# A hybrid decoder layer on eight cores: the last attention unit and the gate products, with two gate slots loaded sooner and two scans and their products inside the unit

## The chip, the cores and the metric

One Trainium2 chip, all 8 cores. Each core owns 128 of the 1024 rows of the output and streams all the weights from HBM itself; the cores don't talk to each other. The metric is the device time in microseconds of the slowest core, and the numbers of runs are medians.

## The reference, cut to what is computed

```python
def rmsnorm(x, g):
    return x * rsqrt(mean(x * x, -1) + EPS) * g

h = concatenate([meta, x])                       # 16 + 1024 rows of 1024
hn = rmsnorm(h, norm_mix_g)
qa, ka, va, qb, kb, vb, ga, gb = split(hn @ w_in)   # 8 x 1024 columns
qa, ka = rope(qa), rope(ka)
# branch A, 8 heads: difference of two softmaxes of 64 columns each
p = softmax(where(causal, qa @ ka.T / 8, -inf))
oa = (p[0] - lam * p[1]) @ va
# branch B, 16 heads: stick breaking
z = qb @ kb.T / 8
log_1m = where(strict, log_sigmoid(-z), 0)
excl = cumsum(log_1m, reverse=True) without its own term
ob = where(strict, exp(log_sigmoid(z) + excl), 0) @ vb
merged = sigmoid(ga) * (rmsnorm(oa, subln_g) * 0.8 @ w_out_a) + sigmoid(gb) * (ob @ w_out_b)
h = h + merged @ w_out
h = h + square(relu(rmsnorm(h, norm_mlp_g) @ w_up)) @ w_down
out = rmsnorm(h, norm_final_g)[16:]
```

All products keep float32 accuracy by splitting each operand into a high and a low float32r part and adding three products (low x high, high x low, high x high).

## The kernel before

**Stages.** `stage_attend` normalizes and transposes the rows, then runs eight attention units (`UNITS`). Unit u makes queries, keys and values of one head pair of each branch (16 products, `P_Q`, `P_KA`, `P_KB`, `P_V`), scores "A0", "A1", "B0", "B1" against all 1040 keys, turns them into weights in the buffers `att`, transposes these in groups of three tiles (`turn`) and multiplies them with the values (`weigh`, which the tables call "values"). Then come 16 **gate slots** (`gate_slot`): four slots make one of four 512-column products for the gates. `stage_finish` is the rest: 44 **row slots** of 1 MB of weights for `w_out_b`, `w_out_a`, `w_out`, `w_up` and `w_down`, of which the first eight are loaded before it begins.

**Weights.** A unit slot or gate slot is 512 KB. SyncE loads it into raw memory (`load_w`), ScalarE copies out the high part (`split`, L714), VectorE subtracts to get the low part (`split`, L1015), and TensorE waits for the count of low parts, `w_lo_done`. In this text slot G0 is `FIRST_GATE`, G1 the next, up to G15, and R0 to R43 are the row slots. The gate slots cycle through five raw places: three of `w_raw`, then `rope`, then `mask`, which the units no longer need by then. G0 to G2 are loaded by the units' own loop. G3 goes to `rope` and G4 to `mask`. Slot n from G5 on goes where slot n-5 was, and its load waits until that one is split.

**Order.** Every engine runs a written order. On SyncE it is: G3; R0, R2, R3 (R0 waits for the scores A1, R2 and R3 for values product 4); G4 (waits until all scores are masked, since it overwrites the mask); R1, R4, R5; G5 to G15; R6, R7; and then, behind `gate_done`, R8 and on. All go down one queue.

In the unit's second half (`values_phase`) the engines do: VectorE masks the scores (`add_mask`), takes the row maximum (`row_max`), mixes the two softmaxes (`mix`: 1/sum, coefficient, and one pass over 1040 columns, L1093 to L1097), and runs the running product of branch B (`scan`, L1105); ScalarE does `exp` and two sigmoids per B head (`sigmoids`, L798, L800); the product of scan and sigmoid (`take`, L404) runs on GpSimd. `rows_high` and `rows_low` (L838, L1123) split R0 and R1. Between all these stand the copies of value products out of their banks (`values_high` L772, `values_low` L1056) and of transposed weights (`turned_high` L785, `turned_low` L1065).

TensorE's order in the gates is the table `GATE_ITEMS`: behind gate slot n it does the items listed for n, the transposes and value products that are left of the last unit. So `("values", "B0", 1)` behind slot 4 waits until group 1 of head B0 has been transposed and its low part taken, and both engines make that low part behind the splits that stand before it in their own order:

```python
for n in range(N_SLOTS - FIRST_GATE):
    for kind, what, group in GATE_ITEMS.get(n, []):
        if kind == "turn":
            turned_high(w, what, group)
    split(first + n + RING)
```

Thus the copy for an item behind slot n stands behind the split of slot n+3. `RING` is 4, the number of split slots that are held.

Of the kernel before, what the change touches and what calls it, by code (L numbers as in the profile page):

```python
# [80 lines left out]

GATE_ITEMS = {
# [3 lines left out]
}  # L86
LAST_VALUES = 13


FIRST_PRODUCTS = [P_V, P_V + 1, P_V + 2, P_KA, P_KB, P_V + 3, P_KA + 1, P_KB + 1, P_Q, P_KA + 2, P_KB + 2, *range(P_V + 4, PRODUCTS)]  # L90
# [170 lines left out]
def stage_attend(nc, block, s, ps, a, hn_hi, hn_lo, outs, o_ssum, o_gain, tables_at, k_all, att, x_rows, minus_half, ident, rows, q_early, q_first):  # L261
# [145 lines left out]
    def _(sp):  # L407
# [69 lines left out]
            sp.dma_start(rows.place(n), rows.weights(n, a)).then_inc(rows.sem(n), 16)  # L477
        
        load_w(FIRST_GATE + 3)
        sp.wait_ge(scored, 3 * (len(HEADS) * (UNITS - 1) + 2))  # L480
        load_row_slot(0)
        for n in EARLY_ROWS[0]:
# [3 lines left out]
        load_row_slot(1)  # L486
        for n in EARLY_ROWS[1]:
            load_row_slot(n)
        for n in range(FIRST_GATE + 5, N_SLOTS):
            load_w(n)  # L490
        for n in EARLY_ROWS[2]:
            load_row_slot(n)
# [199 lines left out]
    def _(act):  # L692
# [124 lines left out]
        def values_phase(u):  # L817

            exp(u, 1)
            values_high(u, 4)  # L820
            values_high(u, 5)
            sigmoids(u, "B0")
            if u == UNITS - 1:
                rows_high(0)
            values_high(u, 6)
            turned_high(u, "A", 0)
            values_high(u, 7)
            turned_high(u, "A", 1)
            sigmoids(u, "B1")
            values_high(u, 8)  # L830

        def rows_high(n):
# [100 lines left out]
        for u in range(2, UNITS):  # L933
            w, first = u - 1, UNIT_SLOTS * u
            turned_high(w, "A", 2)
            split(first + S_KA)
            split(first + S_KB)
            copy_queries(u)
            turned_high(w, "B0", 0)
            split(first + S_V)  # L940
            copy_keys(u, 0)
            turned_high(w, "B0", 1)
            split(first + S_V + 1)
            copy_keys(u, 1)
            turned_high(u, "q", 0)
            keys_a_high(u, 0)
            turned_high(w, "B0", 2)
            copy_keys(u, 2)
            split(first + UNIT_SLOTS)
            turned_high(w, "B1", 0)  # L950
            keys_a_high(u, 1)
            keys_b_high(u, 0)
            shift_b(w, 0)
            turned_high(w, "B1", 1)
            keys_b_high(u, 1)
            keys_a_high(u, 2)
            keys_b_high(u, 2)
            turned_high(w, "B1", 2)
            split(first + UNIT_SLOTS + 1)
            meta_shift(u)  # L960
            out_part(w)
            shift_b(w, 1)
            values_high(u, 0)
            values_high(u, 1)
            exp(u, 0)
            values_high(u, 2)
            values_high(u, 3)
            out_square(w)
            values_phase(u)

        w, first = UNITS - 1, FIRST_GATE
        turned_high(w, "A", 2)
# [7 lines left out]
            if n == 5:  # L980
                ob_high(0)
            if n == 8:
                shift_b(w, 0)
            if n == 10:
                rows_high(1)
            if n == LAST_VALUES:
                out_part(w)
            if n == LAST_VALUES + 1:
                shift_b(w, 1)
                ob_high(1)  # L990
            if n % GATE_SLOTS == GATE_SLOTS - 1:
                open_gates(n // GATE_SLOTS)
# [3 lines left out]
    def _(dve):  # L996
# [140 lines left out]
        def values_phase(u):  # L1137

            add_mask(u, "A1")
            row_max(u, 1)  # L1140
            values_low(u, 2)
            values_low(u, 3)
            add_mask(u, "B0")
            values_low(u, 4)
            mix(u)
            values_low(u, 5)
            add_mask(u, "B1")
            scan(u, "B0")
            values_low(u, 6)
            turned_low(u, "A", 0)  # L1150
            values_low(u, 7)
            turned_low(u, "A", 1)
            if u == UNITS - 1:
                rows_low(0)
            values_low(u, 8)

        dve.memset(ones[:, :], 1.0).then_inc(zeroed, 1)
# [107 lines left out]
        for u in range(2, UNITS):  # L1265
# [35 lines left out]
            values_low(u, 1)  # L1301
            out_sum(w)
            sum_b(w, 1)
            values_phase(u)

        w, first = UNITS - 1, FIRST_GATE
        turned_low(w, "A", 2)
# [2 lines left out]
        for n in range(N_SLOTS - FIRST_GATE):  # L1310
            if n == 7:
                fold_b(w, 0)
            for kind, what, group in GATE_ITEMS.get(n, []):
                if kind == "turn":
                    turned_low(w, what, group)
            if n == 0:
                scan(w, "B1")
            split(first + n + RING)
            if n == 6:
                ob_low(0)  # L1320
            if n == 8:
                sum_b(w, 0)
            if n == LAST_VALUES:
                fold_b(w, 1)
                out_sum(w)
            if n == LAST_VALUES + 1:
                sum_b(w, 1)
                rows_low(1)
                ob_low(1)

    @block.gpsimd
    def _(pool):
# [23 lines left out]
        for c in range(len(K_CHUNKS)):  # L1356
            times_sin(1, c)
        take(pool, 1, "B0")
        for u in range(2, UNITS + 1):
            if u < UNITS:  # L1360
                rotate_queries(pool, u)
            take(pool, u - 1, "B1")
            if u < UNITS:
                for c in range(len(K_CHUNKS)):
                    times_sin(u, c)
                take(pool, u, "B0")

    return gate_done, gate_copied, masked, o_squared, t_lo_done
# [496 lines left out]
```

## Time and profile before

| | us |
|---|---|
| median of 3 runs | 695.58 |
| lowest and highest run | 694.4, 695.79 |
| the profiled execution, its own time | 695.86 |
| its span, core 1 (the slowest) | 694.0 |
| its shortest core, core 3 | 687.9 |
| TensorE busy | 663.7 (96%) |
| VectorE busy | 503.7 (73%) |
| ScalarE busy | 393.7 (57%) |
| GpSimd busy | 97.0 (14%) |

Times of the trace are microseconds from the start of the span of the core named. In the kernel before, unit 7 (the last) runs from about 460 to 518, the gate slots from 518 to 551.8, and the last stage from there to the end. A busy share is an average over these: TensorE is pipelined and its ends are modelled, so that 96% doesn't say that it is the limit everywhere.

### The profile page before, as it was taken

What the parts mean: (1) busy time and instruction counts of PE and PEld (TensorE: products, weight loads), DVE (VectorE), ACT (ScalarE), POOL (GpSimd) and SP (SyncE); (2) the same over time, 40 slices, a digit from 0 to 9 for tenths busy, and PEclk for the clock granted to TensorE, in tenths of its full rate; (3) what the DMA queues carried; (4) which work ended last, traced back from release to release, by engine and by line L of the source; (5) the groups of instructions that cost most, each with busy time, mean ns of one, the idle gap of its engine ahead of it and who ended that gap; (6) DMA issues with size and microseconds to landing.
All of it is one profiled execution on the core that took longest, in us unless ns stands there. A gap on an engine that the chain in (4) does not pass through costs nothing.

```text
span 694.0 us, 11427 instructions; the slowest of 8 cores (687.9 to 694.0 us)
## 1 busy us (share of the span) xinstructions
PE 663.7 (96%) x4504; PEld 627.2 (90%) x4504; DVE 503.7 (73%) x721; ACT 393.7 (57%) x608; POOL 97.0 (14%) x97
## 2 busy tenths in 40 slices
PE   3999999999999999999999999999997999999985
PEld 2998899999999999999999999999996877788863
DVE  4878787666756776575577667657666899998875
ACT  5664644554555546454554635555565877877663
POOL 2220010033014102401410140041011100000000
PEclk9999999999999999999999999999998999999998
DMA  8852034014302311330241034014289899999991
GB/s 254 270 154 77 23 87 98 31 32 103 111 1 82 103 31 32 87 97 1 56 127 32 8 87 120 1 42 112 92 243 318 256 301 298 321 309 311 313 301 60
DMA packets 41269, 93.38 MB, mean 135 GB/s; under 512 B 4720, under 2 KB 18032, under 8 KB 39680
## 3 DMA queue, kind: packets, MB, share of 16 engines
q1 hardware_dynamic: 41216, 92.65, 45.2%
q8 instruction: 36, 0.59, 0.4%
q14 instruction: 17, 0.14, 0.1%
HBM read 87.85 MB, written 0.52 MB: 127 GB/s over the span
## 4 chain that ended last, share of the span: by engine, by line
PE 68%; issue 20%; DVE 5%; DMA 3%; ACT 1%; POOL 1%; SPq 1%; POOLq 0%; ACTq 0%; DVEq 0%
PE banks L581 8%; PE banks L580 8%; PE banks L582 8%; PE banks L559 8%; PE banks L560 8%; PE banks L561 8%; PE banks L638 3%; PE banks L661 3%; DMA w_raw<-in_w_units 2%; PE banks L619 2%; PE banks L620 2%; PE banks L505 1%; PE banks L577 1%; PE banks L576 1%; PE banks L656 1%
## 5 line engine op out<-in xcount | busy, mean ns | idle before, releaser
L580 PE MATMUL banks<-w_lo,hn_hi 128*128 128x256 f32 (+1 forms) x520 | 147.4, 283 | 0.0
L581 PE MATMUL banks<-w_hi,hn_lo 128*128 128x256 f32 (+1 forms) x520 | 146.9, 283 | 0.0
L582 PE MATMUL banks<-w_hi,hn_hi 128*128 128x256 f32 (+1 forms) x520 | 146.8, 282 | 0.0
L559 PE MATMUL banks<-hn_hi,w_lo 128*128 128x344 f32 (+1 forms) x384 | 125.0, 326 | 1.5 <-DVE w_lo L1015 1.0
L560 PE MATMUL banks<-hn_lo,w_hi 128*128 128x344 f32 (+1 forms) x384 | 123.2, 321 | 0.0
L561 PE MATMUL banks<-hn_hi,w_hi 128*128 128x344 f32 (+1 forms) x384 | 122.9, 320 | 0.0
L582 PEld LDWEIGHTS banks<-w_hi,hn_hi 128*128 128x128 f32 (+1 forms) x520 | 97.6, 188 | 0.5
L580 PEld LDWEIGHTS banks<-w_lo,hn_hi 128*128 128x128 f32 (+1 forms) x520 | 97.3, 187 | 0.5
L581 PEld LDWEIGHTS banks<-w_hi,hn_lo 128*128 128x128 f32 (+1 forms) x520 | 97.3, 187 | 0.5
L1015 DVE TENSOR_TENSOR w_lo<-w_raw,w_hi 128x1024 fp32r<-128x1024 f32 x56 | 69.4, 1242 | 9.2 <-ACT w_hi L714 8.7
L559 PEld LDWEIGHTS banks<-hn_hi,w_lo 128*128 128x128 f32 x384 | 72.3, 188 | 1.9 <-issue 1.2
L560 PEld LDWEIGHTS banks<-hn_lo,w_hi 128*128 128x128 f32 x384 | 72.3, 188 | 0.0
L561 PEld LDWEIGHTS banks<-hn_hi,w_hi 128*128 128x128 f32 x384 | 72.2, 188 | 0.0
L1056 DVE TENSOR_TENSOR v<-banks,v 128x256 fp32r<-128x256 f32 (+1 forms) x65 | 27.2, 418 | 55.6 <-ACT v L772 55.5
L772 ACT ACTIVATE v<-banks 128x256 fp32r<-128x256 f32 (+1 forms) x65 | 24.5, 376 | 69.7 <-PE banks L582 69.6
L404 POOL TENSOR_TENSOR att<-att 128x1039 f32<-128x1039 f32 x14 | 29.2, 2086 | 246.3 <-DVE att L1105 246.3
L714 ACT ACTIVATE w_hi<-w_raw 128x1024 fp32r<-128x1024 f32 x56 | 58.6, 1060 | 8.5 <-DMA w_raw<-in_w_units 7.4
L785 ACT ACTIVATE at<-banks 128x384 fp32r<-128x384 f32 x72 | 35.3, 491 | 39.0 <-PE banks L638 38.8
L1065 DVE TENSOR_TENSOR at<-banks,at 128x384 fp32r<-128x384 f32 x72 | 39.9, 555 | 24.0 <-ACT at L785 23.1
L1658 DVE TENSOR_TENSOR f_lo<-hn_raw,f_hi 128x2048 fp32r<-128x2048 f32 x21 | 48.1, 2289 | 8.0 <-ACT f_hi L1582 7.8
L1582 ACT ACTIVATE f_hi<-hn_raw 128x2048 fp32r<-128x2048 f32 x21 | 40.1, 1917 | 12.1 <-DMA hn_raw<-in_w_rows 8.5
L1105 DVE TENSOR_TENSOR_SCAN att<-att,ones 128x1040 f32<-128x1040 f32 x16 | 37.1, 2320 | 12.5 <-ACT att L800 12.5
(239 smaller groups left out, 1448.9 us busy)
## 6 DMA issues: line engine op xcount, KB each, us to landing
hn_raw<-in_w_rows SPq DMA_DIRECT2D x31, 1024.0 KB, 13.8
w_raw<-in_w_units SPq DMA_DIRECT2D x58, 512.0 KB, 5.5
f_raw<-in_w_rows SPq DMA_DIRECT2D x10, 1024.0 KB, 14.4
att<-in_x SPq DMA_DIRECT2D x6, 512.0 KB, 11.9
rope<-rope SPq DMA_DIRECT2D x64, 43.0 KB, 1.9
first_raw<-in_w_rows SPq DMA_DIRECT2D x2, 1024.0 KB, 8.5
rope<-in_w_units SPq DMA_DIRECT2D x3, 512.0 KB, 5.2
mask<-in_w_units SPq DMA_DIRECT2D x3, 512.0 KB, 8.3
```

Source lines behind the costliest of these rows:

```text
L559: pe.matmul(out, lo(slot, k, P), x_hi, start=(k == 0), stop=False)
L560: pe.matmul(out, hi(slot, k, P), x_lo, start=False, stop=False)
L561: mm = pe.matmul(out, hi(slot, k, P), x_hi, start=False, stop=(k == KT - 1))
L580: pe.matmul(out, x_hi, lo(slot, k % 4, 2 * P), start=(k == 0), stop=False)
L581: pe.matmul(out, x_lo, hi(slot, k % 4, 2 * P), start=False, stop=False)
L582: mm = pe.matmul(out, x_hi, hi(slot, k % 4, 2 * P), start=False, stop=(k == KT - 1))
L714: act.activation(parts(n)[0], raw(n)[0], ACT.Copy).then_inc(w_hi_done, 1)
L1015: dve.tensor_tensor(parts(n)[1], raw(n)[0], parts(n)[0], ALU.subtract).then_inc(w_lo_done, 1)
L1065: dve.tensor_tensor(at[:, ring, 1, :], ps[:, T_BANK, 0:TILE_GROUP * P], at[:, ring, 0, :], ALU.subtract).then_inc(t_lo_done, 1)
L1105: dve.tensor_tensor_scan(r, r, ones[:, 0:1].broadcast_to([P, L]), 1.0, ALU.mult, ALU.mult).then_inc(scanned, 1)
L1582: act.activation(as_in(rows.place(n), high_part(n)), runs_of(rows.place(n)), ACT.Copy).then_inc(w_hi_done, 1)
L1658: dve.tensor_tensor(as_in(rows.place(n), low_part(n)), runs_of(rows.place(n)), as_in(rows.place(n), high_part(n)), ALU.subtract).then_inc( ...
```

## The change

1. SyncE loads G5 and G6 behind G3, ahead of R0; G7 is the first behind R5.
2. For the last unit `values_phase` is replaced by `last_values_phase`. VectorE mixes right behind the masking of B0, splits R0 ahead of the masking of B1, and runs both scans and both products (`take`) in the unit. ScalarE splits R0 ahead of `values_high(4)` and runs all four sigmoids ahead of `values_high(6)`.
3. The scan of B1 leaves the gate loop, and GpSimd makes no product of unit 7.
4. The items of B1 stand one slot earlier from slot 7 on; `LAST_VALUES` is 12.
5. The split of R1 moves: on ScalarE from slot 10 to 9, on VectorE from slot 14 to slot 11.

Of the two functions below with the name `last_values_phase` the first is ScalarE's and the second VectorE's.

```diff
 GATE_ITEMS = {
-    6: [("values", "B0", 2)], 7: [("turn", "B1", 0)], 9: [("values", "B1", 0), ("turn", "B1", 1)],
-    11: [("values", "B1", 1), ("turn", "B1", 2)], 13: [("values", "B1", 2)],
+    6: [("values", "B0", 2), ("turn", "B1", 0)], 8: [("values", "B1", 0), ("turn", "B1", 1)],
+    10: [("values", "B1", 1), ("turn", "B1", 2)], 12: [("values", "B1", 2)],
 }
-LAST_VALUES = 13
+LAST_VALUES = 12
...
         load_w(FIRST_GATE + 3)
+        load_w(FIRST_GATE + 5)
+        load_w(FIRST_GATE + 6)
         sp.wait_ge(scored, 3 * (len(HEADS) * (UNITS - 1) + 2))
         load_row_slot(0)
...
-        for n in range(FIRST_GATE + 5, N_SLOTS):
+        for n in range(FIRST_GATE + 7, N_SLOTS):
             load_w(n)
...
+        def last_values_phase(u):
+            exp(u, 1)
+            rows_high(0)
+            values_high(u, 4)
+            sigmoids(u, "B0")
+            values_high(u, 5)
+            sigmoids(u, "B1")
+            values_high(u, 6)
+            turned_high(u, "A", 0)
+            values_high(u, 7)
+            turned_high(u, "A", 1)
+            values_high(u, 8)
...
-            if n == 10:
+            if n == 9:
                 rows_high(1)
...
+        def last_values_phase(u):
+            add_mask(u, "A1")
+            row_max(u, 1)
+            values_low(u, 2)
+            values_low(u, 3)
+            add_mask(u, "B0")
+            mix(u)
+            values_low(u, 4)
+            rows_low(0)
+            add_mask(u, "B1")
+            values_low(u, 5)
+            scan(u, "B0")
+            take(dve, u, "B0")
+            values_low(u, 6)
+            turned_low(u, "A", 0)
+            scan(u, "B1")
+            values_low(u, 7)
+            turned_low(u, "A", 1)
+            take(dve, u, "B1")
+            values_low(u, 8)
...
-            if n == 0:
-                scan(w, "B1")
             split(first + n + RING)
...
+            if n == LAST_VALUES - 1:
+                rows_low(1)
```

**SyncE, from the end of unit 7 to the gate slots.** Each row is a load, with the count it waits for. Before:

```order
L422 DMA w_raw<-in_w_units 128x1024 [waits w_lo_done] x2
L422 DMA rope<-in_w_units 128x1024 [waits ka_lo_done]
L477 DMA first_raw<-in_w_rows 128x2048 [waits scored]
L477 DMA hn_raw<-in_w_rows 128x4x512 [waits v_done] x2
L422 DMA mask<-in_w_units 128x1024 [waits masked]
L477 DMA first_raw<-in_w_rows 128x2048 [waits scored]
L477 DMA hn_raw<-in_w_rows 128x4x512 [waits v_done] x2
L422 DMA w_raw<-in_w_units 128x1024 [waits w_lo_done] x3
```

The rows are G1 and G2, G3, R0, R2 and R3, G4, R1, R4 and R5, and G5 to G7. With the change:

```order
L422 DMA rope<-in_w_units 128x1024 [waits ka_lo_done]
L422 DMA w_raw<-in_w_units 128x1024 [waits w_lo_done] x2
L477 DMA first_raw<-in_w_rows 128x2048 [waits scored]
L477 DMA hn_raw<-in_w_rows 128x4x512 [waits v_done] x2
L422 DMA mask<-in_w_units 128x1024 [waits masked]
L477 DMA first_raw<-in_w_rows 128x2048 [waits scored]
L477 DMA hn_raw<-in_w_rows 128x4x512 [waits v_done] x2
L422 DMA w_raw<-in_w_units 128x1024 [waits w_lo_done]
```

G5 and G6 have moved ahead of R0, and only G7 is left in the last row.

**VectorE, second half of unit 7.** Before, from the low part of values product 4:

```order
L1056 TENSOR_TENSOR v<-banks,v 128x4x64
L1093 RECIPROCAL z_inv<-z_sum 128x2
L1095 TENSOR_SCALAR z_coef<-z_inv,z_sum,neg_lam 128x1
L1097 SCALAR_TENSOR_TENSOR att<-att,z_coef 128x1040
L1056 TENSOR_TENSOR v<-banks,v 128x4x64
L1081 SCALAR_TENSOR_TENSOR att<-banks,mask 128x352
L1081 SCALAR_TENSOR_TENSOR att<-banks,mask 128x344 x2
L1105 SCALAR_TENSOR_TENSOR att<-att,ones 128x1040
L1056 TENSOR_TENSOR v<-banks,v 128x4x64
L1065 TENSOR_TENSOR at<-banks,at 128x384
```

With the change, from the same place in the work (the mix):

```order
L1113 SCALAR_TENSOR_TENSOR att<-att,z_coef 128x1040
L1072 TENSOR_TENSOR v<-banks,v 128x4x64
L1139 TENSOR_TENSOR k_stack<-first_raw,table_high 128x2048
L1097 SCALAR_TENSOR_TENSOR att<-banks,mask 128x352
L1097 SCALAR_TENSOR_TENSOR att<-banks,mask 128x344 x2
L1072 TENSOR_TENSOR v<-banks,v 128x4x64
L1121 SCALAR_TENSOR_TENSOR att<-att,ones 128x1040
L404 TENSOR_TENSOR att<-att 128x1039
L1072 TENSOR_TENSOR v<-banks,v 128x4x64
L1081 TENSOR_TENSOR at<-banks,at 128x384
L1121 SCALAR_TENSOR_TENSOR att<-att,ones 128x1040
```

The mix stands ahead of values product 4, the split of R0 ahead of the masking of B1, and each scan (L1121) is followed by its product (L404), the first one at once, the second two copies later.

**VectorE, from the end of unit 7 into the gates.** Before:

```order
L1065 TENSOR_TENSOR at<-banks,at 128x384
L1015 TENSOR_TENSOR w_lo<-w_raw,w_hi 128x1024
L1015 TENSOR_TENSOR w_lo<-rope,w_hi 128x1024
L1065 TENSOR_TENSOR at<-banks,at 128x384
L1105 SCALAR_TENSOR_TENSOR att<-att,ones 128x1040
L1015 TENSOR_TENSOR w_lo<-mask,w_hi 128x1024
L1015 TENSOR_TENSOR w_lo<-w_raw,w_hi 128x1024
L1065 TENSOR_TENSOR at<-banks,at 128x384
```

With the change:

```order
L1081 TENSOR_TENSOR at<-banks,at 128x384
L1031 TENSOR_TENSOR w_lo<-w_raw,w_hi 128x1024
L1031 TENSOR_TENSOR w_lo<-rope,w_hi 128x1024
L1081 TENSOR_TENSOR at<-banks,at 128x384
L1031 TENSOR_TENSOR w_lo<-mask,w_hi 128x1024
L1031 TENSOR_TENSOR w_lo<-w_raw,w_hi 128x1024
L1081 TENSOR_TENSOR at<-banks,at 128x384
```

The rows are the low part of A's last group, the splits of G2 and G3, B0's first group, (before: the scan of B1,) the splits of G4 and G5, and B0's second group. The scan is gone from between them.

## Rows read from the trace of the kernel before

**Rows 1.** Chain of waits, core 1, 510 to 552: start, us, what
```profile
511.06 16.72 DMA w_raw<-in_w_units
527.80 1.06 ACT w_hi L714
...
530.12 0.48 DVE at L1065
...
533.57 0.43 PE banks L546
...
537.28 0.23 PE banks L546
```

**Rows 2.** Windows, core 1: busy of PE, PEld, DVE, ACT, POOL, PEclk, DMA share, GB/s
```profile
502.00:504.00 2.00, 2.00 (x19) 2.00 (x18) 0.08 (x1) 0.39 (x1) 0.00 (x0) 1.00 0.00 0
530.00:535.00 5.00, 4.36 (x13) 3.76 (x14) 3.63 (x6) 3.82 (x6) 0.00 (x0) 0.50 1.07 344
511.00:551.00 40.00, 36.41 (x198) 31.33 (x197) 30.34 (x36) 26.65 (x38) 4.94 (x2) 0.91 1.00 310
552.00:553.00 1.00, 1.00 (x6) 0.79 (x5) 1.00 (x1) 1.00 (x4) 0.26 (x1) 1.00 0.00 0
554.00:674.00 120.00, 115.47 (x524) 92.54 (x523) 107.81 (x77) 88.07 (x69) 1.26 (x1) 1.00 1.00 308
```

**Rows 3.** Timeline of SyncE's loads, core 1: start, us, line, target, count
```profile
485.82 0.33 SPq L422 DMA_DIRECT2D rope<-in_w_units  x1
494.02 0.33 SPq L477 DMA_DIRECT2D first_raw<-in_w_rows  x1
503.50 1.32 SPq L477 DMA_DIRECT2D hn_raw<-in_w_rows  x2
511.06 9.77 SPq L422 DMA_DIRECT2D w_raw<-in_w_units  x3
551.76 0.81 SPq L1476 DMA_DIRECT2D f_raw<-in_w_rows  x2
```

**Rows 4.** Timeline of TensorE, core 1; in brackets the idle before, and its end
```profile
514.53 0.49 PE L638 MATMUL banks<-ident,att 128*128 128x128 f32 x3
530.64 1.01 PE L661 MATMUL banks<-at,v 128*128 128x256 f32 x3 [3.46 <-DVE at L1065]
```

**Rows 5.** Timeline of VectorE, core 1
```profile
488.92 1.23 DVE L1015 TENSOR_TENSOR w_lo<-w_raw,w_hi 128x1024 fp32r<-128x1024 f32 x1
...
503.92 0.42 DVE L1056 TENSOR_TENSOR v<-banks,v 128x256 fp32r<-128x256 f32 x1 [2.10 <-ACT v L772]
504.77 1.30 DVE L1097 SCALAR_TENSOR_TENSOR att<-att,z_coef 128x1040 f32<-128x1040 f32 x1
510.26 2.33 DVE L1105 TENSOR_TENSOR_SCAN att<-att,ones 128x1040 f32<-128x1040 f32 x1 [1.79 <-ACT att L800]
515.14 0.42 DVE L1056 TENSOR_TENSOR v<-banks,v 128x256 fp32r<-128x256 f32 x1 [1.78 <-ACT v L772]
516.05 2.28 DVE L1123 TENSOR_TENSOR k_stack<-first_raw,table_high 128x2048 fp32r<-128x2048 f32 x1
```

**Rows 6.** Timeline of ScalarE, core 1
```profile
503.51 0.39 ACT L772 ACTIVATE v<-banks 128x256 fp32r<-128x256 f32 x1 [1.98 <-PE banks L582]
506.75 1.28 ACT L798 ACT_TABLE_LOAD   x1
510.14 1.90 ACT L838 ACTIVATE table_high<-first_raw 128x2048 fp32r<-128x2048 f32 x1
```

**Rows 7.** Line 404, the products on VectorE: durations min/median/max ns
```profile
L404 DVE TENSOR_TENSOR att<-att x2: 1232/1233/1234, 86.6 to 94.4; 128x1039 f32<-128x1039 f32 x2
```

**Rows 8.** Windows of core 3, columns as in rows 2
```profile
525.00:530.00 5.00, 3.28 (x17) 2.48 (x16) 3.15 (x4) 3.91 (x5) 1.46 (x1) 1.00 1.03 351
```

**Rows 9.** Timeline of SyncE: core 3, then core 1's last row
```profile
548.43 0.81 SPq L1476 DMA_DIRECT2D f_raw<-in_w_rows  x2
683.49 0.83 SPq L1498 DMA_DIRECT2D out_rows<-f_merged  x2
...
689.63 0.83 SPq L1498 DMA_DIRECT2D out_rows<-f_merged  x2
```

More of the change, by code:

```diff
@@ L822, in values_phase @@
             sigmoids(u, "B0")
-            if u == UNITS - 1:
-                rows_high(0)
             values_high(u, 6)
@@ L968, in _ @@
             out_square(w)
-            values_phase(u)
+            if u < UNITS - 1:
+                values_phase(u)
+        last_values_phase(UNITS - 1)
         w, first = UNITS - 1, FIRST_GATE
@@ L1152, in values_phase @@
             turned_low(u, "A", 1)
-            if u == UNITS - 1:
-                rows_low(0)
+            values_low(u, 8)
[18 more added lines that the diff above has]
+            take(dve, u, "B1")
             values_low(u, 8)
@@ L1303, in _ @@
             sum_b(w, 1)
-            values_phase(u)
+            if u < UNITS - 1:
+                values_phase(u)
+        last_values_phase(UNITS - 1)
         w, first = UNITS - 1, FIRST_GATE
@@ L1327, in _ @@
                 sum_b(w, 1)
-                rows_low(1)
                 ob_low(1)
@@ L1358, in _ @@
         take(pool, 1, "B0")
-        for u in range(2, UNITS + 1):
-            if u < UNITS:
-                rotate_queries(pool, u)
+        for u in range(2, UNITS):
+            rotate_queries(pool, u)
             take(pool, u - 1, "B1")
-            if u < UNITS:
-                for c in range(len(K_CHUNKS)):
-                    times_sin(u, c)
+            for c in range(len(K_CHUNKS)):
+                times_sin(u, c)
+            if u < UNITS - 1:
                 take(pool, u, "B0")
```

## The prediction

> **What bounds the kernel now.** I read the chain of waits first, then windows of the stretch where it leaves TensorE, then the timelines of each engine there. Up to 510 the chain is nothing but matmuls. Then it leaves TensorE for a load: the one of G5, 16.72 us from issue to landing at 527.8 [rows 1]. ScalarE's split of G5 stands ahead of the copy for the item behind slot 4, so TensorE sits idle for 3.46 us, from 527.18 to 530.64 [rows 4]. After that its granted clock is 0.50, the lower of its two levels (1.2 GHz), and a gate matmul takes 0.43 us instead of 0.23 [rows 1, 2]. The last gate slot ends at 551.76, where SyncE is released to load R8 [rows 3].
>
> The reader should see why that load is late. SyncE's queue holds nothing to move at 502 to 504 (0 GB/s) [rows 2], and between 485.82 and 503.50 it issues only G3 and R0 [rows 3]. Then R2, R3, G4, R1, R4, R5, 5.5 MB of weights, go ahead of G5 in the one line, and from 511 to 551 the transfer engines are full, at 310 GB/s. So they are from 554 to 674, at 308 GB/s [rows 2]. Both TensorE and the stream of weights are near their limit at the end, and a gain has to hold for both.
>
> **The loads.** G5 needs the place of G0 and G6 that of G1. G1's low part is made from 488.92 on, 1.23 us [rows 5], and G0's long before, so both loads are issued by about 490.2, 3.8 us before R0, behind them on SyncE's queue, may go at 494.02 [rows 3]. They have 1.05 MB to move, 3.4 us at 310 GB/s, in a stretch with none. R0's delay I take as 0; if it came 3.4 us later it would land at about 503 instead of before 502 [rows 2], and only ScalarE's split of R0 waits for it. Bounds 0 and 1.5 us.
>
> G7 takes G5's position behind R5. It may be issued only when G2 is split, about 520.5 (the end of the 9.77 us in which SyncE issues three loads [rows 3]), while the 5.5 MB ahead of it still move. The bytes ahead of it are those that were ahead of G5, so it lands at 527.8 as G5 did.
>
> **TensorE in the gates.** Removed: the 3.46 us of waiting. Also the slow clock. From 530.64 to 537.28 TensorE did slots 5 and 6 (12 matmuls) and three groups of transposes or value products. At full clock the matmuls take 12 x 0.23 = 2.76. From 537.28 to 551.76, at full clock, it did nine slots (54 x 0.23 = 12.42) and six such groups, which leaves (14.48 - 12.42)/6 = 0.34 for a group. So the 6.64 us would be 2.76 + 1.02 = 3.8: another 2.8 us. Together 6.3, and gates without any wait would end at 545.5.
>
> Added: the wait for G7. Its split stands ahead of the copy for the item behind slot 6. From landing to item the chain took 527.80 to 530.64 [rows 1, 4], and takes that again. TensorE comes to this item at 527.18 + 2 x 0.34 + 2 x 1.38 = 530.6. So it waits nothing, to within 0.1. Behind it a slot takes 14.48/9 = 1.61 us and a load of 0.52 MB 1.69 us at 310 GB/s, 1.52 at the 344 of [rows 2]: the same pace, with ScalarE and VectorE in between, and VectorE has R1's split (2.28 [rows 5]) inside the gates now. What this leaves I bound by 0 from below and by core 3 from above: there G5 landed earlier, the clock stayed at 1.00 though TensorE was busy only 3.28 of 5.00 us [rows 8], and the gates ended at 548.43 [rows 9], 2.9 above 545.5. I take 1.2, nearer to 0, since there G5 and G6 were still late and here they are not. The gates then end at 546.7: **-5.1**.
>
> **The unit's second half.** VectorE gets 2.33 (scan B1) and 2 x 1.23 (products [rows 7]) more, 4.8 us, and loses 2.28 to nobody: R0's split only moves. What covers it are its idle times: 2.10 ahead of the copy of product 4, 1.79 ahead of the scan, 1.78 ahead of the copy of product 7 [rows 5], 5.7 in all. The order decides whether they can be used. ScalarE is free from 501.5 (503.51 less 1.98 idle [rows 6]), splits R0 in 1.90, and copies product 4 on time. The sigmoids of B0 (table load 1.28 at 506.75 [rows 6], end 510.2) start behind that copy at 503.9 instead, and end at 507.4. VectorE is free of the masking of B0 at 501.8 (503.92 less 2.10), and both exponentials are there at 501.5; the mix, 1.73 from the end of a copy at 504.34 to 506.07 [rows 5], is done by 503.6. Then it copies product 4 (0.4), splits R0, 504.3 to 506.6, and masks B1 as its scores come, until 508.5 at the latest, as now (510.26 less 1.79). Copy of product 5, scan and product of B0 run from 508.5 to 512.4; the copies of product 6 (0.4) and of A's group 0 (0.5 [rows 1]) end near 513.4, and TensorE transposes next at 514.53 [rows 4]: **0**. Scan B1 ends at 515.7, product 7's copy, which comes at 515.14 now, and A's group 1 at 516.7, the second product at 517.9. The split of R0 (516.05 to 518.33 [rows 5]) is gone from there, so that G2 and G3 are split no later than now. If the cover is gone, the first thing late is A's group 0, and behind it TensorE. On GpSimd nothing waits. The scan out of slot 0 makes VectorE 2.3 us earlier for G4 and G5, which nothing needs before 525: 0.
>
> **The last stage.** From R8's issue to the output's it took 137.87 us on core 1 and 135.06 on core 3 [rows 3, 9]. TensorE's work shifts by 5.1. So does R8's issue, but the stream has R6 and R7 to finish: it is 1.05 MB shorter and ends them 3.4 us sooner, near 547.8, and the hole at 552 to 553 (0 GB/s [rows 2]) closes to about 1 us. The stream's restart thus moves by 4.8 to 5.1; I charge **+0.2**.
>
> **Sum.** -5.1 + 0.2 = -4.9. Against the profiled execution's own 695.86 (span 694.0 on core 1) that is 690.96; the median of the runs is 0.28 lower, so 690.7.
>
> **The rivals.** *The stream is the only bound.* It is full for 160 of the last 180 us [rows 2]. Then the end moves by the bytes taken out of it, 3.4 us, whatever TensorE does: 692.2. Against it: core 3 reached its gates' end 3.3 us before core 1 and its output 6.1 before, with the same bytes [rows 3, 9]. The Trainium skill says in "SBUF — State Buffer", section "A bandwidth-pool intuition that's wrong", that HBM is almost always the end-to-end bottleneck; by that rule this rival is the case, and the trace agrees for the stream's share but not for cores 1 and 3.
>
> *The wait moves whole.* If G7 lands 3.5 us later than I say, 3.46 and the 2.8 of clock come back behind slot 6, and the time is 695.6, no change. For it: G7 is issued 9.4 us later than G5 was. Against: the line ahead of it is not empty then.
>
> *Slower: VectorE becomes late in the unit.* If its idle times can't be used, since each copy still waits for its matmul, A's group 0 comes up to 4.8 us late; TensorE waits in the transposes at 514.53, and its clock falls as it did behind 530.64, 2.8 more. That is 7.6 against 5.1 gained: +2.5, 698.1. It decides from a wait of about 2.3 us with the fall, or 5.1 without. Against it stands the timeline above, with 1.1 us to spare at A's group 0; group 1, needed near 517, is the weakest place.
>
> *It doesn't do what it says*: the two loads still wait for places until 503; no change, 695.6. What speaks against it is the split of G1 at 488.92 [rows 5].
>
> **How the numbers follow.** A measurement tells 0.2% (1.4 us) from no change. Forecast, a gain of 3.8 to 6.3 us: 0.66. Stream: 0.14. Some smaller gain, 1.4 to 3 us, from waits that add up behind slot 6: 0.05. Moved whole or without effect: 0.08. Slower: 0.07. Faster 0.85, same 0.08, slower 0.07. The range runs from 688.9 (no wait at all in the gates, 6.3, and 0.4 for the copies inside the unit that come sooner) to 693.8 (the stream's 692.2 with R0's 1.5 us on top), and leaves out no change and slower.
>
> **What would show it.** Right: G5 and G6 in transfer by 495; no idle of TensorE over 1 us between 510 and 546 and a granted clock of 1.00 there; the scan of B0 before 509.5; R8's issue at 546 to 547.5 on core 1; from there 135 to 138 us to the output. Wrong: ScalarE waiting past 528.5 for G7, a gap ahead of the transposes at 514.5, or an end of the gates at 546.7 with a last stage over 138 us, which would be the stream.

## The result, and the profile after

| | before | after |
|---|---|---|
| median, 22 runs each | 694.81 | 693.82 |
| the profiled execution's own time | 695.86 | 693.6 |
| its span, slowest core | 694.0 (core 1) | 691.7 (core 2) |
| its shortest core | 687.9 | 687.0 |
| TensorE, VectorE busy | 663.7, 503.7 | 662.5, 505.4 |
| GpSimd busy | 97.0 | 91.8 |

Two of the 22 runs of before and six of those after were in a slower state (705 us and more); medians in this document are of all runs, ratios and their intervals of the others alone. The ratio to before is 0.998, interval 0.9971 to 0.9988: a gain of 1.4 us (0.8 to 2.0). 4.9 was forecast, and 693.82 lies at the upper edge of the range, just outside (by 0.02; the 692.2 and 1.5 that the edge was made of add up to 693.7). The two profiled executions lie 2.3 us apart and the medians 1.0, so the traces show a little more of a gain than the runs. They show it on the slowest core (2.3) more than on the shortest (0.9).

Two new waits stand in the gates, and a third at their end. First the loads, in SyncE's rows of the kernel after, core 2:

```profile
485.35 0.33 SPq L422 DMA_DIRECT2D rope<-in_w_units  x1
485.72 4.42 SPq L422 DMA_DIRECT2D w_raw<-in_w_units  x2
493.66 0.33 SPq L477 DMA_DIRECT2D first_raw<-in_w_rows  x1
...
519.88 0.33 SPq L422 DMA_DIRECT2D w_raw<-in_w_units  x1
...
550.47 0.81 SPq L1512 DMA_DIRECT2D f_raw<-in_w_rows  x2
```

G5 and G6 are issued by 490.1, R0 at 493.66, as early as before [rows 3]; ScalarE splits R0 at 501.07 without waiting for it. G7 goes at 519.88 and R8 at 550.47. The windows of the same core, in the columns of [rows 2]:

```profile
490.00:495.00 5.00, 5.00 (x43) 5.00 (x41) 3.75 (x10) 1.80 (x5) 0.00 (x0) 1.00 0.52 120
502.00:504.00 2.00, 2.00 (x19) 2.00 (x18) 1.63 (x3) 1.82 (x3) 0.00 (x0) 1.00 0.00 0
530.00:535.00 5.00, 3.55 (x18) 2.86 (x18) 4.34 (x6) 4.45 (x8) 0.00 (x0) 1.00 0.89 273
535.00:540.00 5.00, 2.87 (x12) 2.36 (x12) 4.01 (x6) 3.00 (x5) 0.00 (x0) 0.80 0.95 271
540.00:545.00 5.00, 5.00 (x24) 4.16 (x23) 3.01 (x4) 4.15 (x5) 0.00 (x0) 0.86 0.97 296
554.00:674.00 120.00, 116.62 (x530) 93.61 (x529) 109.99 (x78) 89.01 (x70) 0.64 (x1) 1.00 1.00 309
```

The two loads move at 490 to 495. The clock is still 1.00 where it was 0.50 before [rows 2]; instead it falls later, to 0.80 and 0.86 as means over 5 us. TensorE's timeline there shows why (the last bracket is the idle time before and its releaser):

```profile
529.50 0.39 PE L550 MATMUL banks<-w_hi,hq_hi 128*128 128x512 f32 x1
531.45 0.62 PE L663 MATMUL banks<-at,v 128*128 128x256 f32 x3 [1.56 <-DVE at L1081]
...
534.76 0.39 PE L550 MATMUL banks<-w_hi,hq_hi 128*128 128x512 f32 x1
537.28 0.59 PE L663 MATMUL banks<-at,v 128*128 128x256 f32 x3 [2.13 <-DVE junk L1135]
```

The wait behind slot 4 [rows 4] is gone. The first of these stands behind slot 6, the second behind slot 8. The chain of waits leads through both, the first of them from the load on:

```profile
519.88 8.71 DMA w_raw<-in_w_units
528.61 1.07 ACT w_hi L716
529.70 1.23 DVE w_lo L1031
530.92 0.48 DVE at L1081
531.45 0.64 PE banks L663 x3
...
536.11 0.69 DVE ob L1145
536.80 0.35 DVE junk L1135
537.14 0.14 issue
537.28 0.59 PE banks L663 x3
537.87 0.43 PE banks L640 x3
538.30 0.43 PE banks L548
```

G7 lands at 528.6. Behind the second wait a gate matmul takes 0.43 us, as before behind the first [rows 1]. The second wait has nothing to do with a load. L1135 is `fold_b`, which adds up the two halves of head B0's result in the bank that `("values", "B1", 0)` will overwrite, and `weigh` waits for it. On VectorE, core 2:

```profile
534.97 1.23 DVE L1031 TENSOR_TENSOR w_lo<-w_raw,w_hi 128x1024 fp32r<-128x1024 f32 x1 [0.16 <-ACT w_hi L716]
536.11 0.69 DVE L1145 TENSOR_TENSOR ob<-outs,ob 128x512 fp32r<-128x512 f32 x1
536.71 0.42 DVE L1135 TENSOR_REDUCE junk<-banks 128x128 f32<-128x256 f32 x1
...
547.46 2.29 DVE L1139 TENSOR_TENSOR k_stack<-first_raw,hn_high 128x2048 fp32r<-128x2048 f32 x1
549.66 0.42 DVE L1135 TENSOR_REDUCE junk<-banks 128x128 f32<-128x256 f32 x1
```

The fold of B0 waits its turn behind G10's split and `ob_low(0)`. It stands where it stood before, but its user has moved from behind slot 9 to behind slot 8. The last two rows are the third place: R1's low part (2.29) now stands ahead of the fold of B1. ScalarE, core 2, shows who waits for that one:

```profile
550.11 0.37 ACT L817 ACTIVATE o_part<-banks,z_inv 128x128 f32<-128x128 f32 x1 [3.54 <-DVE junk L1135]
550.51 0.31 ACT L809 ACTIVATE junk<-junk 64x128 f32<-64x128 f32 x1
551.22 0.63 ACT L858 ACTIVATE ob<-outs 128x512 fp32r<-128x512 f32 x1 [0.40 <-DVE outs L1151]
551.75 0.58 ACT L733 ACTIVATE hn_raw<-banks 128x512 f32<-128x512 f32 x1
...
552.52 3.70 ACT L1618 ACTIVATE f_hi<-hn_raw 128x2048 fp32r<-128x2048 f32 x2
```

The last row is the high split of R2, ScalarE's first work of the last stage. TensorE itself goes straight on from the gates with the products of R0 and R1, which are split by then, and R2 is the first that it can lack (its wait for R2's low part is 0.90 us on this core). The split begins 2.05 us after R8's issue. Per core, from the same rows of each (R8's issue; R2's split; waits of TensorE over 0.5 us in the gates):

| core | before | after |
|---|---|---|
| 0 | 551.62; 552.42; 3.40 | 548.85; 550.46; 2.25 |
| 1 | 551.76; 552.56; 3.46 | 550.82; 552.44; 1.15 + 2.19 |
| 2 | 551.46; 552.26; 4.33 | 550.47; 552.52; 1.56 + 2.13 |
| 3 | 548.43; 549.23; 1.72 + 1.22 | 547.63; 550.35; 2.39 |
| 4 | 551.10; 552.02; 3.90 | 550.24; 552.93; 2.63 |
| 5 | 548.92; 549.71; 2.77 + 0.87 | 545.67; 548.38; 1.22 |
| 6 | 550.41; 551.33; 2.57 + 1.22 | 546.32; 549.05; 1.46 |
| 7 | 551.58; 552.37; 3.69 | 549.76; 552.46; 2.16 |

The latest R2 split was at 552.56 and is at 552.93: the gates' end moved, and R2's split on the slowest core did not. The output is issued at 687.17 on core 2, against 689.63 [rows 9]. That gain lies inside the last stage: from R2's split to the output 134.65 us against 137.07. Core 1 of before is the extreme one there, as its seven others have 134.3 to 135.7. As means of all eight cores, R8's issue is 1.9 us sooner (548.7 against 550.7), R2's split 0.4 sooner, and the output 1.6 sooner. On core 1 of before ScalarE waited 12 times for a transfer there, 14.3 us in all, with R8 issued at 551.76; on core 2 of after 9 times, 10.2 us, with R8 issued 1.3 us sooner and the loads ahead of it two shorter.

### The profile page after: what moved, and what is told of

It is laid out like the page before. It is cut to its first block, busy times and chain, and to the rows that moved or that the text cites. A ratio compares the mean times of both kernels' runs of the same rounds, so it can differ in the third digit from the quotient of the medians.

```text
span 691.7 us, 11427 instructions; the slowest of 8 cores (687.0 to 691.7 us)
## 1 busy us (share of the span) xinstructions
PE 662.5 (96%) x4504; PEld 625.9 (90%) x4504; DVE 505.4 (73%) x723; ACT 393.1 (57%) x608; POOL 91.8 (13%) x95
## 4 chain that ended last, share of the span: by engine, by line
PE 66%; issue 21%; DVE 7%; DMA 3%; ACT 2%; SPq 0%; POOL 0%; POOLq 0%; ACTq 0%; DVEq 0%
PE banks L582 8%; PE banks L583 8%; PE banks L584 8%; PE banks L561 8%; PE banks L562 8%; PE banks L563 8%; PE banks L640 3%; PE banks L663 2%; PE banks L621 2%; PE banks L622 2%; DVE w_lo L1031 1%; DMA w_raw<-in_w_units 1%; PE banks L658 1%; DMA x_rows<-in_norm_mix_g 1%; PE banks L659 1%
## 5 line engine op out<-in xcount | busy, mean ns | idle before, releaser
L404 POOL TENSOR_TENSOR att<-att 128x1039 f32<-128x1039 f32 x12 | 24.3, 2024 | 203.1 <-DVE att L1121 203.1
L1121 DVE TENSOR_TENSOR_SCAN att<-att,ones 128x1040 f32<-128x1040 f32 x16 | 37.1, 2320 | 10.7 <-ACT att L802 10.7
```

The source lines that it names most:

```text
L1121: dve.tensor_tensor_scan(r, r, ones[:, 0:1].broadcast_to([P, L]), 1.0, ALU.mult, ALU.mult).then_inc(scanned, 1)
```

## The experiments

**Theory.** The early loads do what the forecast says, but two places that the same change moves give most of it back: the fold of B0 behind slot 8, and R1's split ahead of the fold of B1. **Rivals:** the stream of weights limits the end whatever is mended; the wait for G7 behind slot 6 decides; the unit's new order costs VectorE more than it gives. All kernels compute the whole reference, and each was timed side by side with before. That was done on two chips at three times, at which before itself took 692.72, 693.0 and 695.45, so ratios are compared.

| run | what it is | median | ratio (95%) |
|---|---|---|---|
| e10_changed_again | the change | 693.36 | 0.9974 (0.9961 to 0.9986) |
| e1_fold | change, fold of B0 earlier | 689.88 | 0.9961 (0.9948 to 0.9974) |
| e2_r1 | change, R1's low part later | 689.97 | 0.9961 (0.9949 to 0.9973) |
| e3_fold_r1 | both | 688.34 | 0.9931 (0.9918 to 0.9944) |
| e12_best_again | the same as e3_fold_r1 | 690.73 | 0.9938 (0.9922 to 0.9953) |
| e4_loads_only | before, loads | 689.80 | 0.9957 (0.9945 to 0.9969) |
| e9_unit_only | before, unit's order | 693.18 | 1.0000 (0.9991 to 1.0008) |
| e7_loads_unit | before, both | 690.71 | 0.9961 (0.9946 to 0.9976) |
| e6_items | change, items in their old slots | 692.53 | 0.9964 (0.9951 to 0.9978) |
| e5_no_loads | change without the loads | 696.50 | 1.0043 (1.0027 to 1.0059) |
| e8_g7 | e3, G7 ahead of R5 | 689.72 | 0.9955 (0.9938 to 0.9972) |
| e11_no_unit | e3 without the unit's order | 692.53 | 0.9963 (0.9950 to 0.9976) |

e1 to e4 were timed beside one another, e5, e7, e8 and e9 at another time, e6, e10, e11 and e12 at a third. The intervals are about 1 us wide to either side, so a difference of 1 us between two rows is not shown by the ratios alone.

**e1_fold**: only the fold of B0 moves, ahead of G10's split on VectorE.

```diff
-            if n == 7:
-                fold_b(w, 0)
             for kind, what, group in GATE_ITEMS.get(n, []):
                 if kind == "turn":
                     turned_low(w, what, group)
+            if n == 6:
+                fold_b(w, 0)
             split(first + n + RING)
```

> The changed kernel with one step moved on VectorE: the fold of head B0 (fold_b of 0) stands right behind the copy for slot 6's transpose, ahead of G10's split, instead of behind G10's split and ob_low. Theory T (TensorE's value product behind slot 8 waits for this fold, 2.1 us on cores 0, 1 and 2, and its clock falls there): the wait is gone, the granted clock stays 1.00 up to 546, R8 is issued at 547.5 to 548.5 on core 2 instead of 550.47, and the median is 1 to 2.5 us below the changed kernel's 693.8. Rival S (the stream of weights alone sets the end): R8 is issued sooner, but the median stays within 0.4 us of 693.8.

The wait for the fold is gone on all cores. What is left of waits over 1 us is one, on core 4, for G7: 2.52 us behind slot 6. R8's issue comes at 544.08 to 548.66, and R2's split 2.7 to 2.9 later. The gain over the change is 0.9 us against e10 and 1.3 against its first measurement, at or below the lower end of what was expected, and the intervals of e1 and e10 overlap.

**e2_r1**: only R1's low part moves back, behind `sum_b(w, 1)`.

```diff
-            if n == LAST_VALUES - 1:
-                rows_low(1)
             if n == LAST_VALUES:
                 fold_b(w, 1)
                 out_sum(w)
             if n == LAST_VALUES + 1:
                 sum_b(w, 1)
+                rows_low(1)
```

> The changed kernel with the low part of R1 back behind sum_b of the second B head, where it stood before. Theory T says that R1's 2.29 us stand ahead of the fold of B1, for which ScalarE waits 3.5 us before it opens the last gates and splits R2, so that the last stage begins no sooner than before although the gates end sooner: R2's high split starts 1 to 2 us sooner than 552.5 on core 2, R8's issue stays at 550.5, the median falls by 0.3 to 1 us from 693.8. Rival S: no change beyond 0.4 us. If the place is harmless, ScalarE's wait stays as long with another releaser.

ScalarE's timeline, core 2, with the same three steps as above:

```profile
546.88 0.37 ACT L817 ACTIVATE o_part<-banks,z_inv 128x128 f32<-128x128 f32 x1 [1.33 <-DVE junk L1135]
...
548.78 0.60 ACT L733 ACTIVATE hn_raw<-banks 128x512 f32<-128x512 f32 x1 [0.17 <-PE banks L550]
...
549.57 3.71 ACT L1617 ACTIVATE f_hi<-hn_raw 128x2048 fp32r<-128x2048 f32 x2
```

Its wait of 3.54 is 1.33, and R2's split follows R8's issue (548.78) by 0.8. The waits for the fold stay on every core (1.25 to 2.17). The ratio lies 0.9 us below e10 and 1.3 below the first measurement of the change, at the upper end of what was expected or above it. R8's issue was to stay at 550.5 on core 2 and came 1.7 sooner, so part of what core 2 shows isn't the edit; the means of the eight cores, 547.1 here and 547.4 in e10, do agree.

**e3_fold_r1**: both edits.

> Both moves together: the fold of B0 ahead of G10's split and R1's low part behind sum_b of the second B head. Theory T: gates end near 547.5 and the last stage begins with them, 2 to 3.5 us below 693.8, so 690.3 to 691.8. Rival S: within 0.4 us of 693.8, whatever the gates do.

The only row of TensorE with an idle time before it on core 0, its slowest, from 524 to 550, and VectorE of the same core around the fold:

```profile
532.10 0.62 PE L663 MATMUL banks<-at,v 128*128 128x256 f32 x3 [0.18 <-DVE at L1081]
```

```profile
534.54 0.55 DVE L1081 TENSOR_TENSOR at<-banks,at 128x384 fp32r<-128x384 f32 x1
535.01 0.42 DVE L1135 TENSOR_REDUCE junk<-banks 128x128 f32<-128x256 f32 x1
535.34 1.22 DVE L1031 TENSOR_TENSOR w_lo<-w_raw,w_hi 128x1024 fp32r<-128x1024 f32 x1
```

Five of the eight cores have no wait over 0.5 us, R8 is issued at 543.64 to 547.50, R2's split starts at 548.29 at the latest, against 552.56 in before. The gain is 4.8 us by the ratio (3.9 to 5.7), and 2.1 more than with either edit alone, with intervals that don't meet. That is somewhat more than 0.9 to 1.3 for each would give; why is open.

What the last stage is counted from can be read in these three kernels. From R2's split to the output it is 133.6 to 133.7 us on 23 of their 24 cores, and 133.8 on one. From R8's issue it is 136.3 to 136.6 in e1, where R1's low part stands ahead of the fold of B1, and 134.4 to 134.6 in e2 and e3, where it doesn't. So that place costs 2.0 us of the last stage in e1. The same bytes are loaded in the same order as in the change, so the stream as the only bound falls.

**e4_loads_only** and **e9_unit_only**: each half of the change in the kernel before. **e7_loads_unit** has both, with the items and R1's low part where they were. In e7 and e9 ScalarE's split of R1 stands at slot 9 as in the change; it wasn't varied by itself. Against before, e4 and the VectorE part of e9:

```diff
         load_w(FIRST_GATE + 3)
+        load_w(FIRST_GATE + 5)
+        load_w(FIRST_GATE + 6)
...
-        for n in range(FIRST_GATE + 5, N_SLOTS):
+        for n in range(FIRST_GATE + 7, N_SLOTS):
```

```diff
-            values_phase(u)
+            if u < UNITS - 1:
+                values_phase(u)
+        last_values_phase(UNITS - 1)
...
-            if n == 0:
-                scan(w, "B1")
             split(first + n + RING)
```

> The kernel before with only the loads of G5 and G6 ahead of R0; unit, products, items and R1's split as before. Theory T (the loads are the part that pays): the wait of 3.46 us behind slot 4 shrinks, a wait for G7 of 1.5 to 3 us behind slot 6 replaces it, the fold of B0 has its slot of grace, and the scan of B1 costs little; the median is 1 to 3 us below the kernel before, as good as or better than the whole change. Rival (the unit's new order is needed for a gain): within 0.5 us of the kernel before.

> The kernel before with the unit's new order alone: mix, both scans and both products inside the unit on VectorE, R0's split ahead; loads, items and R1's low part as before. Theory T: the late G5 still bounds, so within 0.8 us of the kernel before. If VectorE made TensorE late in the unit (the slower rival of the prediction), it is 1.5 us or more above.

> Loads and the unit's new order, but the items of B1 at their old slots (9, 11, 13) and R1's low part behind sum_b as before. Theory T: the fold of B0 (ahead of slot 7's split) has a slot of grace more, TensorE waits less than 0.5 us behind slot 9, and the time is that of the loads alone (ratio 0.9957) within 0.7 us. If the unit's order were harmful or useful by itself it would differ from that by over 1 us.

The loads alone give 3.0 us, the unit's order alone nothing, to within 0.6. So it does not cost either, and the slower rival falls. Together they give 2.7. Two expectations missed. e4 has no wait for G7 behind slot 6, where 1.5 to 3 us were expected: all its cores still wait 1.72 to 1.74 behind slot 4, and by then G7's copy is ready. In e7 cores 2 and 4 wait 1.50 and 2.38 behind slot 9, where less than 0.5 was expected; they wait for a copy that stands behind the split of G10, which ScalarE gets late from its load (1.19 and 1.92 us of waiting for the transfer). The other steps, the earlier items and R1's split, turn this into 1.4 to 1.8.

**e6_items** puts only the items and `LAST_VALUES` back. R1's low part, which is placed by `LAST_VALUES`, comes one slot later, still ahead of the fold of B1.

```diff
-    6: [("values", "B0", 2), ("turn", "B1", 0)], 8: [("values", "B1", 0), ("turn", "B1", 1)],
-    10: [("values", "B1", 1), ("turn", "B1", 2)], 12: [("values", "B1", 2)],
+    6: [("values", "B0", 2)], 7: [("turn", "B1", 0)], 9: [("values", "B1", 0), ("turn", "B1", 1)],
+    11: [("values", "B1", 1), ("turn", "B1", 2)], 13: [("values", "B1", 2)],
 }
-LAST_VALUES = 12
+LAST_VALUES = 13
```

> The changed kernel with the items of B1 at their old slots (9, 11, 13), R1's low part behind slot 12's split, ahead of the fold of B1, which now stands behind slot 13's. Theory T: the wait for the fold of B0 goes; R1's 2.29 us now end one slot ahead of the fold that ScalarE waits for, so part of their price goes as well, and the time is that of the loads with the unit (ratio 0.9961) to 1 us above it. If early items were the useful part of the change it would be above the changed kernel.

2.5 us of gain, 0.2 less than e7, with R2's split 2.6 to 2.7 behind R8's issue. So by this pair R1's place costs hardly anything in the total, against 2.1 between e1 and e3; both kernels have waits of 1.3 to 2.4 us for copies behind splits on their slowest core, which may hide it. No wait for the fold is left. The early items are thus what brings in the second wait, and with the fold moved they are worth having: e3 lies 2.1 below e7 and e12 1.6, by the ratios.

**e5_no_loads**: the change, but the loop loads G5 and G6 in their old places.

```diff
         load_w(FIRST_GATE + 3)
-        load_w(FIRST_GATE + 5)
-        load_w(FIRST_GATE + 6)
...
-        for n in range(FIRST_GATE + 7, N_SLOTS):
+        for n in range(FIRST_GATE + 5, N_SLOTS):
```

> The changed kernel without its loads: G5 and G6 stand behind R5 on SyncE's queue again; unit, items and R1's split as changed. Theory T: the 3.5 us of waiting behind slot 4 and the slow clock are back, and the fold of B0 behind G10's split and R1 ahead of the fold of B1 cost what they cost, so that nothing is gained: 0 to 2 us above the kernel before. If the unit's new order carried the gain of the change, it would stay 1 us or more below the kernel before.

It is slower than before by 3.0 us (1.9 to 4.1), more than the 0 to 2 expected. Each core has both waits, 2.20 to 4.13 behind slot 4 and 1.06 to 2.45 behind slot 8, and R2's split 2.7 behind R8. This is what the rest of the change costs when the loads don't pay for it. As the unit's order alone costs nothing (e9), it is the items and R1's split.

**e8_g7**: e3, with G7's load ahead of R5, against the wait behind slot 6.

```diff
-        for n in EARLY_ROWS[1]:
-            load_row_slot(n)
-        for n in range(FIRST_GATE + 7, N_SLOTS):
+        load_row_slot(4)
+        load_w(FIRST_GATE + 7)
+        load_row_slot(5)
+        for n in range(FIRST_GATE + 8, N_SLOTS):
```

> Both moves (fold of B0 ahead of G10's split, R1 behind sum_b), and G7 loaded ahead of R5: R1, R4, G7, R5, G8 and on. The same bytes, 1 MB less ahead of G7. Theory T: G7 lands 2 to 3 us sooner than near 529, ScalarE's wait for it and the one of TensorE behind slot 6 go, R8 is issued at 543.5 to 545.5 on the slowest core, and the time is 0.5 to 2 us below the version with both moves (ratio 0.9931). Rival S: no change beyond 0.4 us, since the bytes are the same. If the next load, G8 behind R5, takes over, the wait moves behind slot 8 and the gain is under 0.5.

A miss: 1.7 us above e3 and 1.2 above e12 by the ratios, where 0.5 to 2 below was expected. The intervals overlap slightly, so they don't prove that it is worse, but nothing speaks for the gain. The execution traced was the slowest of its six (692.52 against the median of 689.72), so its waits may be longer than usual. Two windows and two of TensorE's waits, core 0:

```profile
515.00:520.00 5.00, 5.00 (x39) 4.77 (x38) 4.11 (x7) 3.02 (x6) 0.00 (x0) 1.00 0.97 335
520.00:525.00 5.00, 5.00 (x31) 4.38 (x30) 4.69 (x5) 3.30 (x5) 0.00 (x0) 1.00 0.69 241
```

```profile
534.12 0.47 PE L549 MATMUL banks<-w_lo,hq_hi 128*128 128x512 f32 x1 [1.17 <-DVE w_lo L1032]
536.71 0.59 PE L664 MATMUL banks<-at,v 128*128 128x256 f32 x3 [0.99 <-DVE junk L1136]
```

G7's load must wait until G2 is split, and with R5 now behind it the transfer engines run dry (0.69 from 520 to 525, where core 0 of e3 has 0.99 and 329 GB/s). G8, behind R5, is late in G7's place, and TensorE waits for its low part directly. Six cores show such a wait, 0.58 to 1.50 us. The second row is the wait for the fold, which is back on seven cores. On these traces the order R5, G7 of the change is the better one: R5 fills the time in which G7 has no place.

**e11_no_unit**: e3, with the unit as in before (scan of B1 in slot 0, GpSimd makes its products) and ScalarE's split of R1 at slot 10 instead of 9. On VectorE:

```diff
-            if u < UNITS - 1:
-                values_phase(u)
-        last_values_phase(UNITS - 1)
+            values_phase(u)
...
+            if n == 0:
+                scan(w, "B1")
             split(first + n + RING)
```

> The kernel before with the loads, the items of B1 one slot earlier and the fold of B0 ahead of G10's split; the unit, the scan of B1 in slot 0 and GpSimd's products as before. Theory T: the unit's order adds nothing, so this equals the version with both moves (ratio 0.9931) within 0.7 us. If the unit's order makes the early items possible (scan and product of B1 sooner), it is 1 us or more above that, near the loads alone (0.9957).

A miss too: it should have equalled e3 and stands 1.7 to 2.2 us above e12 and e3. All eight cores wait 1.72 to 1.74 behind slot 4. Core 1's TensorE, VectorE and GpSimd there:

```profile
527.93 0.62 PE L663 MATMUL banks<-at,v 128*128 128x256 f32 x3 [1.74 <-DVE at L1067]
```

```profile
521.01 2.32 DVE L1107 TENSOR_TENSOR_SCAN att<-att,ones 128x1040 f32<-128x1040 f32 x1
523.25 1.20 DVE L1017 TENSOR_TENSOR w_lo<-mask,w_hi 128x1024 fp32r<-128x1024 f32 x1
524.36 3.05 DVE L1017 TENSOR_TENSOR w_lo<-w_raw,w_hi 128x1024 fp32r<-128x1024 f32 x1
527.33 0.55 DVE L1067 TENSOR_TENSOR at<-banks,at 128x384 fp32r<-128x384 f32 x1
```

```profile
523.41 2.92 POOL L404 TENSOR_TENSOR att<-att 128x1039 f32<-128x1039 f32 x1 [9.70 <-DVE att L1107]
```

The scan is over when the splits begin; what is late is the split of G5, which takes 3.05 us where such a split takes 1.23 elsewhere, beside GpSimd's product. e4 has the same wait on all eight cores, 1.72 to 1.74. So the unit's order is worth some 2 us, but only beside early loads: in before, G5 is itself late, and its split comes after GpSimd is done.

**e10_changed_again** and **e12_best_again** repeat the change and e3 on one chip.

> The changed kernel as it is, on the same chip and beside the same runs of the kernel before as the three that follow. Theory T: 0.997 to 0.999 of the kernel before, R2's high split on the slowest core within 1 us of where the kernel before has it, though its gates end sooner.

> The version with both moves (fold of B0 ahead of G10's split, R1 behind sum_b) again, on this chip: 0.992 to 0.994 of the kernel before, and 2.5 to 4 us below the changed kernel run beside it. If the first reading was a lucky chip, it comes out within 1.5 us of the changed kernel.

2.6 us lie between the medians, 2.5 by the ratios. Every core of e10 waits 1.04 to 1.70 for the fold. R2's split on its slowest core, core 6, is at 550.99, 1.6 us sooner than in the trace of before, where within 1 was expected. e12 has no such wait, and its R2 split starts at 544.86 to 547.49 against 548.82 to 551.55. So the gain of e3 holds on a second chip: 4.3 us (3.3 to 5.4).

## Why the prediction was right and wrong

**The loads** were right as loads: issued by 490.1, R0 not delayed. The wait of 3.46 and the slow clock behind it are gone as well, but not by the loads alone, as the sum had it: with them alone 1.72 to 1.74 us of the wait stay on all eight cores (e4), and the rest goes by the unit's order. Alone the loads give 3.0 us.

**TensorE in the gates** is the step that failed, in what it puts under "Added". The term was -5.1 us. R8's issue came 0.9 sooner on core 1, for which it was worked out, and 1.9 as a mean of all cores. The working followed one wait only, that for G7, and it let none of the moved items wait for anything but a transposed copy.
- The item behind slot 8 also waits for `fold_b(w, 0)`, which stayed behind G10's split. Its wait is 1.04 to 2.45 us on 30 of the 32 cores of after, e2, e5 and e10, against a term of 1.2 (0 to 2.9) for all that was not looked at. On core 2 the two waits are 3.69 in all, and behind them the clock falls to 0.80, which the sum had at full.
- The wait behind slot 6 was to be within 0.1. On core 1 TensorE got there when it was worked out to (530.6) and waited 1.15, as G7 landed at 528.9 and not at 527.8. On core 2 the wait is 1.56: TensorE was 0.7 earlier (529.89, the end of the matmul at 529.50) and G7 0.8 later (528.6). It is over 1 us on four cores and at most 0.5 on the other four; G7 lands between 525.7 and 529.6 on the eight. Why it lands so differently, with the same bytes ahead of it, is open.

The forecast end of 546.7 on core 1 was 550.82. With the fold moved, the gates of e3 end at 543.64 to 547.50, and with R1's split moved too the gain is 4.8, in e12 4.3. So what the change takes away was sized well, and what it adds was not.

**The last stage** failed in its mechanism, though its number came out. "TensorE's work shifts by 5.1" was counted from R8's issue. The last stage goes by ScalarE's split of R2, and that stands behind the fold of B1. With `rows_low(1)` ahead of the fold it starts 1.6 to 2.7 us after R8's issue instead of 0.8. The split of R1 was seen to be "inside the gates now" (2.28), but not whom it is ahead of. The length from R8's issue was 136.70 on core 2, inside the 135 to 138 that were to show the step right, so that test could not see the fault. As a mean of the cores it grew by 0.3, and 0.2 had been charged: that is luck, as R2's split comes 1.5 later behind R8's issue and the rest is 1.2 shorter.

**The unit's second half** at 0 was right for the unit: on core 1 the scan of B0 starts at 508.70 (509.5 was the limit), A's group 0 is copied at 512.54, and TensorE does not wait between 510 and 527. The scan and the product that leave the gates were priced at 0 with the reason that G4 and G5 aren't needed before 525. That reason held in before and falls once G5 is early: its split then meets GpSimd's product, and e11, which keeps both in the gates, is 1.7 to 2.2 us slower. The sum came to no harm by it, since the change takes both away.

**The rivals.** The stream as the only bound (692.2) lies near the measured time, and is still wrong: e1, e2 and e3 move the same bytes in the same order and are 0.9 to 3.4 us faster than the change by their ratios. The stream ran at 309 GB/s all the same, and it is not without effect: in the last stage ScalarE waits 14.3 us for transfers on core 1 of before, 10.2 on core 2 of after, and 5.5 on core 0 of e3. The prediction had cited for this rival what the Trainium skill says in "SBUF — State Buffer", section "A bandwidth-pool intuition that's wrong", that HBM is almost always the end-to-end bottleneck. Here the end moved by 0.9 to 3.4 us with the same bytes, so these runs decide against it for this kernel. The wait that moves whole is part of what happened: on four cores it moved behind slot 6, at 1.15 to 2.63 us where these cores had 3.46 to 4.33 before. Nearest came the small gain "from waits that add up behind slot 6", which had 0.05; it should have had far more: the items, R1's split and the scan each change what stands ahead of a waited-for operation, and only G7 was followed through.

## What to carry to other kernels

Where an item is moved to an earlier slot, go through every wait in its own code (`weigh` has four, and two of them hold for the item moved to slot 8), and find for each the row of the engine that releases it: an operation that stayed behind decides as much as the one that moved. Count the next stage from the instruction that its slowest chain begins with, here ScalarE's split of R2, and not from the last event of the stage before. An order that brings nothing alone, as the unit's here, can be worth 2 us beside another, so test combinations by taking each part out of the best version too.

## What the runs showed of the hardware

**A split of VectorE beside a product of GpSimd takes 3.05 us instead of 1.23.** GpSimd's product itself takes 2.92, both in the row above and in this one of the kernel before, core 1, whose sister in the unit took 2.02:

```profile
512.67 2.02 POOL L404 TENSOR_TENSOR att<-att 128x1039 f32<-128x1039 f32 x1 [32.96 <-DVE att L1105]
524.39 2.92 POOL L404 TENSOR_TENSOR att<-att 128x1039 f32<-128x1039 f32 x1 [9.70 <-DVE att L1105]
```

In e11 the product is begun at 523.41, inside the split of 523.25 to 524.45. From that split's end to the product's own, 526.33, it is 1.88 us, about what it takes alone. The next split is begun at 524.36 and ends at 527.41; from the product's end to there it is 1.08, about what a split takes alone. Read this way, each waits for the other's whole instruction, and neither gets slower while it runs. This is what the Trainium skill says in "SBUF — State Buffer", section "SBUF: two separate sides": VectorE with two inputs in SBUF and GpSimd take a shared pair of ports by an exclusive lock, and the loser blocks. The trace agrees, with 3.05 and 2.92 us. TensorE's wait of 1.72 to 1.74 on 16 cores of e4 and e11 is close to that one delay (1.82). In before VectorE has nothing to do beside the product once G4 is split, as G5 is late, so there it costs nothing. That is read from rows. A kernel with the product alone moved was not run, so that the collision is the whole of what e11 lost is not shown.
